# A two-layer decoder trunk: another order for the first chunk, earlier transposes, and tanh ahead of the convolution's activations

**Trace summary.** How to read it: one execution, slowest core, us unless ns; L and a number is a source line. 1 busy time by engine, 2 the same in 40 slices (tenths; PEclk the granted TensorE clock), 3 DMA queues, 4 the chain that set the end, 5 groups by cost and what they waited for, 6 DMA issues and landing times.

```text
span 1368.2 us, 26970 instructions; the slowest of 8 cores (1357.8 to 1368.2 us)
## 1 busy us (share of the span) xinstructions
PE 1103.8 (81%) x8362; PEld 506.3 (37%) x8496; DVE 941.2 (69%) x1242; ACT 899.9 (66%) x1447; POOL 590.4 (43%) x556
## 2 busy tenths in 40 slices
PE   2676877887887768688888888988888889877797
PEld 1323333343444425324334344343343433432243
DVE  3780354535555224379999998998999999988833
ACT  2343345436455233398898898988988989889833
POOL 2000053043152222265565565555655655555556
PEclk9998999999998879699999999999999999998799
DMA  9942251061050480610010010100200200040023
GB/s 206 183 72 52 62 175 33 24 198 56 20 177 17 126 180 16 154 24 10 1 32 2 1 32 2 24 10 1 32 2 1 33 1 1 2 160 26 1 93 154
DMA packets 58233, 82.02 MB, mean 60 GB/s; under 512 B 15568, under 2 KB 44496, under 8 KB 58096
## 3 DMA queue, kind: packets, MB, share of 16 engines
q1 hardware_dynamic: 40640, 61.06, 14.6%
q0 software_dynamic: 17456, 19.24, 9.5%
HBM read 70.04 MB, written 20.45 MB: 66 GB/s over the span
## 4 chain that ended last, share of the span: by engine, by line
PE 34%; ACT 18%; DVE 18%; issue 16%; POOL 5%; SPq 4%; DMA 4%; ACTq 1%; DVEq 0%; another core or an unknown queue 0%; POOLq 0%
PE ps L668 7%; DVE arena L1392 6%; PE ps L837 5%; ACT arena L1138 4%; ACT ps L1153 4%; ACT arena L1147 4%; PE ps L830 4%; SPq L465 4%; DVE arena L1248 3%; PE ps L924 2%; PE ps L936 2%; PE ps L913 2%; PE ps L890 2%; PE ps L787 2%; POOL arena L643 2%
## 5 line engine op out<-in xcount | busy, mean ns | idle before, releaser
L623 POOL TENSOR_TENSOR arena<-arena 128x512 f32<-128x512 f32 (+1 forms) x296 | 373.7, 1263 | 320.8 <-DVE arena L1382 243.2
L1392 DVE TENSOR_TENSOR arena<-arena,ps 128x1024 bf16<-128x1024 f32 (+1 forms) x296 | 355.5, 1201 | 16.4 <-ACT ps L1153 14.7
L1138 ACT ACTIVATE arena<-ps 128x1024 f32<-128x1024 f32 x288 | 292.7, 1016 | 1.0 <-PE ps L896 1.0
L1382 DVE SCALAR_TENSOR_TENSOR arena<-arena 128x512 f32<-128x512 f32 (+1 forms) x296 | 229.5, 775 | 43.0 <-ACT arena L1138 37.7
L1153 ACT ACTIVATE ps<-ps 128x512 f32<-128x512 f32 (+1 forms) x296 | 170.9, 577 | 81.0 <-PE ps L913 36.2
L837 PE MATMUL ps<-arena 128*128 128x512 bf16 (+1 forms) x814 | 200.8, 370 | 19.2 <-DMA arena<-w 9.1
L668 PE MATMUL ps<-arena 128*128 128x512 bf16 (+3 forms) x830 | 176.5, 362 | 35.8 <-ACT arena L1060 16.6
L1147 ACT ACTIVATE arena<-arena 128x512 bf16<-128x512 f32 x288 | 178.9, 621 | 0.1
L936 PE MATMUL ps<-arena 128*64 128x256 bf16 x1152 | 133.2, 291 | 26.4 <-DVE arena L1392 19.0
L668 PEld LDWEIGHTS ps<-arena 128*128 128x128 bf16 x840 | 84.7, 103 | 118.4 <-issue 58.6
L890 PE MATMUL ps<-arena 64*128 64x256 bf16 x1152 | 116.5, 282 | 8.0 <-issue 2.0
(11 more groups left out here) (129 smaller groups left out, 1381.9 us busy)
## 6 DMA issues: line engine op xcount, KB each, us to landing
arena<-x SPq DMA_DIRECT2D x32, 512.0 KB, 5.7
arena<-w POOLq DMA_DIRECT2D x13, 1024.0 KB, 15.6
hd<-arena SPq DMA_DIRECT2D x17, 512.0 KB, 3.0
arena<-hd SPq DMA_DIRECT2D x16, 512.0 KB, 9.8
out<-arena SPq DMA_DIRECT2D x16, 512.0 KB, 2.7
arena<-arena SPq DMA_DIRECT2D x32, 135.0 KB, 3.1
arena<-wout POOLq DMA_DIRECT2D x2, 2048.0 KB, 26.4
x1d<-arena SPq DMA_DIRECT2D x12, 256.0 KB, 2.9
```

What stands on the lines that cost most here:

```text
L623: e.tensor_tensor(out=sx[g % 2][0:p, :, 0:w], in0=e_sb[g % 4][0:p, :, 0, 0:w], in1=e_sb[g % 4][0:p, :, 1, 0:w], op=ALU.add).then_inc(s_s, 1)
L1138: e.activation(out=e_sb[g % 4], in_=zs.rearrange('p (s r q) -> p s r q', s=2, r=2), func=AF.Exp).then_inc(s_e, 1)
L1382: e.scalar_tensor_tensor(out=eb[0:p, :, 1, 0:w], in0=eb[0:p, :, 0, 0:w], scalar=1.0, in1=eb[0:p, :, 1, 0:w], op0=ALU.add, op1=ALU.mult).th ...
L1392: e.tensor_tensor(out=out, in0=e_sb[g % 4][0:p, :, :, 0:w], in1=X.unsqueeze(2).to_broadcast([p, 2, 2, w]), op=ALU.mult).then_inc(s_a, 1)
```

**Starting point.**

| what | before |
|---|---|
| measured, median of 3 | 1370.36 us (1369.84 to 1370.57) |
| the profiled execution's own time | 1369.83 us |
| its span on the slowest core | 1368.2 us |
| TensorE matmul busy | 1103.8 us, 81% |
| VectorE busy | 941.2 us, 69% |
| ScalarE busy | 899.9 us, 66% |
| GpSimd busy | 590.4 us, 43% |

**Task.**

```python
def swa_conv_mixer(h, pos, w_in, sinks, conv_w, conv_b, ln_g, ln_b, w_pw2, w_out):
    b, l, _ = h.shape
    q, k, v, g_a, glu_in, g_b = _split(h @ w_in, AB_SPLITS)
    q = apply_rope(q.reshape(b, l, SWA_HEADS, HEAD_DIM), pos)
    k = apply_rope(k.reshape(b, l, SWA_KV_HEADS, HEAD_DIM), pos)
    v = v.reshape(b, l, SWA_KV_HEADS, HEAD_DIM)
    a = sliding_window_sink_attention(q, k, v, sinks).reshape(b, l, SWA_WIDTH) * jax.nn.silu(g_a)
    u = glu_in[..., :CONV_CHANNELS] * jax.nn.sigmoid(glu_in[..., CONV_CHANNELS:])
    c = jax.nn.silu(layer_norm(causal_depthwise_conv(u, conv_w, conv_b), ln_g, ln_b))
    c = (c @ w_pw2) * jax.nn.silu(g_b)
    return jnp.concatenate([a, c], axis=-1) @ w_out

def reference(...):
    h = jnp.concatenate([meta, x], axis=1)
    ...
    h = h + rms_norm(swa_conv_mixer(rms_norm(h, ab_pre_norm), ...), ab_post_norm)       # layer 0
    h = h + rms_norm(stick_breaking_mixer(rms_norm(h, sb_pre_norm), ...), sb_post_norm) # layer 1
    return h[:, N_META:]
```

**Change tried.** The gated unit's projections of the first chunk now come before its gates ga, and before all of the attention; `ATT0` moves from slot 14 to 22, the weights are loaded in that order, and the transposes of chunk 1 stand among the gated unit's slots. For chunks 0 and 1 the rotary embedding's half-swap is done by ScalarE, which copies four groups of 32 partitions from PSUM (`turn`); VectorE then multiplies twice and subtracts once. In later iterations the transposes of chunk `it + 2` move from `slot_out` to slots of the attention and the convolution, ahead of the shifted copies. In the slots between `slot_ln` and `slot_pw` ScalarE takes the tanh ahead of the convolution's Silu. The tanh has one buffer, `og`, for every chunk.

```diff
--- before.py
+++ after.py
@@ -23,7 +23,7 @@
 
 C_K, C_V, C_Q, C_GLU, C_GA, C_GB = 0, 1, 2, 6, 14, 18
 
-W0_PARTS = [(0, 2), (2, 6), (14, 18), (6, 10), (10, 14), (18, 22)]
+W0_PARTS = [(0, 2), (2, 6), (6, 10), (10, 14), (14, 18), (18, 22)]
 K_ID, K_TRI, K_COMP, K_ONES, K_ONE, K_ID32 = 0, 128, 256, 384, 512, 576
 K_SBM = 608
 LT = T - PAD
@@ -88,7 +88,7 @@
     return PAD if c == 0 else 0
 
 
-ATT0 = 14
+ATT0 = 22
 
 
 def slot_conv(c):
@@ -173,7 +173,7 @@
 def nslots(it):
 
     if it < 0:
-        return 32
+        return 34
     return slot_out(it) + 2 * CH[it][1] if it < NCH else 11
 
 
@@ -184,12 +184,12 @@
     kvq = [('k', 0), ('V', 0)] + [('q', i) for i in range(4)]
     units = [(x, i) for i in range(4) for x in 'ba']
     if it < 0:
-        for t, item in enumerate([('T', b) for b in range(4)] + kvq + [('ga', i) for i in range(4)] + kvq):
+        for t, item in enumerate([('T', b) for b in range(4)] + kvq + units + [('ga', i) for i in range(4)]):
             slots[t].append(item)
         for k in range(4):
-            slots[10 + k].append(('T', 4 + k))
-        for t, item in enumerate(units):
-            slots[ATT0 + 8 + t].append(item)
+            slots[11 + 2 * k].append(('T', 4 + k))
+        for t, item in zip([0, 1, 3, 5, 7, 9], kvq):
+            slots[ATT0 + t].append(item)
     elif it < NCH - 1:
         if it == 0:
             for i in range(4):
@@ -203,8 +203,9 @@
         for s, item in zip(where, late):
             slots[s].append(item)
         if it + 2 < NCH:
-            for k in range(CH[it + 2][1]):
-                slots[slot_out(it) + 2 * k].append(('T', CH[it + 2][0] + k))
+
+            for k, s in zip(range(CH[it + 2][1]), [5, 7, 14, 16] if it > 0 else [4, 5, 10, 12]):
+                slots[s].append(('T', CH[it + 2][0] + k))
     elif it == NCH - 1:
         for k in range(NEARLY):
             slots[5 + k].append(('P', k))
@@ -339,7 +340,7 @@
 
         xfirst = [xin[0], xin[1], hres[1], hres[2]] + [xsecond[:, i, :] for i in range(4)]
         ptmp = [A.f32(512) for _ in range(2)]
-        ths = [ptmp[0]] + [og] * (NCH - 1)
+        th = og
         xs1 = [A.bf16(D) for _ in range(2)]
         x1s = [A.bf16(D) for _ in range(2)]
         junk = A.bf16(D)
@@ -395,6 +396,7 @@
 
         s_pk, s_pv, s_pq, s_pb, s_pa, s_pga, s_pgb = (sem('s_pk'), sem('s_pv'), sem('s_pq'), sem('s_pb'), sem('s_pa'),
                                                       sem('s_pga'), sem('s_pgb'))
+        s_turn = sem('s_turn')
         s_rope, s_radd, s_v, s_th, s_u, s_halo, s_ga, s_gb = (sem('s_rope'), sem('s_radd'), sem('s_v'), sem('s_th'), sem('s_u'),
                                                               sem('s_halo'), sem('s_ga'), sem('s_gb'))
 
@@ -1043,8 +1045,20 @@
                 e.activation(out=cact[:, i, 0:n], in_=zn[i % 2][:, 0:n], func=AF.Silu, scale=vecs[:, V_LNG + i:V_LNG + i + 1],
                              bias=vecs[:, V_LNB + i:V_LNB + i + 1]).then_inc(s_cact, 1)
 
+            def turn(c, r, bk):
+
+                n = dims(c)[3] - dims(c)[2]
+                ac.wait_ge(s_pk if r == 0 else s_pq, c + 1 if r == 0 else 4 * c + r)
+                ac.wait_ge(s_radd, 5 * c + r)
+                for q in range(4):
+                    src = 32 * (q ^ 1)
+                    m_ = e.activation(out=ropeB[32 * q:32 * q + 32, 0:n], in_=bank(bk)[src:src + 32, 0:n], func=AF.Copy)
+                m_.then_inc(s_turn, 1)
+
             def main_work(it, s, kind, i):
                 c = main_chunk(it, s, kind)
+                if kind in 'kq' and c < 2:
+                    turn(c, 0 if kind == 'k' else i + 1, MAIN_BANK[it, s, kind, i])
                 if kind not in ('V', 'b', 'ga', 'gb'):
                     return
                 b0, nb, lo, nt = dims(c)
@@ -1057,7 +1071,7 @@
                     ac.wait_ge(s_pb, 4 * c + i + 1)
                     ac.wait_ge(s_u, 4 * c + i)
                     ac.wait_ge(s_mixa, b0)
-                    e.activation(out=ths[c][:, 0:nt - lo], in_=bank(bk)[:, 0:nt - lo], func=AF.Tanh, scale=0.5).then_inc(s_th, 1)
+                    e.activation(out=th[:, 0:nt - lo], in_=bank(bk)[:, 0:nt - lo], func=AF.Tanh, scale=0.5).then_inc(s_th, 1)
                 elif kind == 'ga':
                     ac.wait_ge(s_pga, 4 * c + i + 1)
                     ac.wait_ge(s_og, b0)
@@ -1090,6 +1104,10 @@
                         conv_out(it, s - slot_conv(it))
                     if s == slot_ln(it):
                         norm_of_conv(it)
+                    if slot_ln(it) < s < slot_pw(it):
+
+                        for kind, i in MAIN[it][s]:
+                            main_work(it, s, kind, i)
                     if s == slot_ln(it) + 1:
                         conv_act(it, 0)
                     elif s == slot_ln(it) + 2:
@@ -1106,8 +1124,9 @@
                         ac.wait_ge(*squared[-1])
                         squared.append((s_sq1, b + 1))
                         e.activation(out=junk, in_=hres[b % 3], func=AF.Square, scale=1.0 / 32.0, accum_out=ss1[:, b:b + 1]).then_inc(s_sq1, 1)
-                for kind, i in MAIN[it][s]:
-                    main_work(it, s, kind, i)
+                if not (0 <= it < NCH and slot_ln(it) < s < slot_pw(it)):
+                    for kind, i in MAIN[it][s]:
+                        main_work(it, s, kind, i)
                 for b in ahead(it, s, 4):
                     square(b)
             ac.wait_ge(s_xn1, NB)
@@ -1203,7 +1222,7 @@
                 dv.wait_ge(s_av, n + 1)
                 dv.wait_ge(s_esink, 1)
                 dv.wait_ge(s_mixa, n)
-                dv.wait_ge(s_u, 4 * (c + 1) if c else 0)
+                dv.wait_ge(s_u, 4 * (c + 1))
                 dv.wait_ge(s_ga, 4 * c + 4)
                 e.tensor_tensor(out=den[:, 0:4 * w].rearrange('p (i q) -> p i q', i=4),
                                 in0=bank(7)[:, 0:4 * w].rearrange('p (i q) -> p i q', i=4),
@@ -1242,18 +1261,23 @@
                 dv.wait_ge(d_cs, 16 * (c + 1))
                 dv.wait_ge(s_radd, 5 * c + r)
                 dv.wait_ge(s_cact, 4 * (c - 1) if c >= 2 else 0)
+                if c < 2:
+
+                    dv.wait_ge(s_turn, 5 * c + r + 1)
+                    dv.wait_ge(s_zk, 1)
+                    e.tensor_tensor(out=ropeA[:, 0:n], in0=bank(bk)[:, 0:n], in1=cs[:, 0, lo:lo + n], op=ALU.mult)
+                    e.tensor_tensor(out=ropeB[:, 0:n], in0=ropeB[:, 0:n], in1=cs[:, 1, lo:lo + n], op=ALU.mult).then_inc(s_rope, 1)
+                    dv.wait_ge(s_rope, 5 * c + r + 1)
+
+                    dst = kT[:, 512 * c + lo:512 * c + lo + n] if r == 0 else qTs[c][:, r - 1, lo:lo + n]
+                    e.tensor_tensor(out=dst, in0=ropeA[:, 0:n], in1=ropeB[:, 0:n], op=ALU.subtract).then_inc(s_radd, 1)
+                    return
                 e.tensor_tensor(out=ropeA[:, 0:n], in0=bank(bk)[:, 0:n], in1=cs[:, 0, lo:lo + n], op=ALU.mult)
                 for q in range(4):
                     src = 32 * (q ^ 1)
                     m_ = e.tensor_tensor(out=ropeB[32 * q:32 * q + 32, 0:n], in0=bank(bk)[src:src + 32, 0:n],
                                          in1=cs[src:src + 32, 1, lo:lo + n], op=ALU.mult)
                 m_.then_inc(s_rope, 1)
-                if c < 2:
-
-                    dv.wait_ge(s_rope, 5 * c + r + 1)
-                    dv.wait_ge(s_zk, 1)
-                    dst = kT[:, 512 * c + lo:512 * c + lo + n] if r == 0 else qTs[c][:, r - 1, lo:lo + n]
-                    e.tensor_tensor(out=dst, in0=ropeA[:, 0:n], in1=ropeB[:, 0:n], op=ALU.add).then_inc(s_radd, 1)
 
             def gained(dst, bk, gcol):
                 return e.tensor_tensor(out=dst, in0=bankbf(bk).rearrange('p (k n) -> p k n', k=8),
@@ -1298,7 +1322,7 @@
                     dv.wait_ge(s_pa, 4 * c + i + 1)
                     dv.wait_ge(s_th, 4 * c + i + 1)
                     dv.wait_ge(s_halo, c + 1)
-                    e.scalar_tensor_tensor(out=ubuf[:, i, 30:30 + n], in0=ths[c][:, 0:n], scalar=1.0, in1=bank(bk)[:, 0:n],
+                    e.scalar_tensor_tensor(out=ubuf[:, i, 30:30 + n], in0=th[:, 0:n], scalar=1.0, in1=bank(bk)[:, 0:n],
                                            op0=ALU.add, op1=ALU.mult).then_inc(s_u, 1)
                 elif kind == 'P':
                     evict(0, i, bk)
```

**Predicted.** Layer 0 has no always busy engine; TensorE stands still at a few places, of which the change moves three. Gains of 12 + 2 + 5 + 3 = 22 us, all on the path, give 1348 us, between 1336 and 1360.

**Outcome.** Change in run time: -1.2%.

The changed kernel takes 0.9877 of the time of the kernel before (95% interval 0.9855 to 0.99), so it is about 16.9 us faster (0.0123 x 1370).

A forecast was written before the change was run, and what follows sets the result against it.

The forecast's parts named there:

- The first chunk: Layer 0's first convolution: with the unit ahead of the attention, the 13.28 us wait for shifted copies goes; 12 us, plus 2.
- The other 2 us of the term: Products after the first chunk's stalls ran slowly, 32 of them taking 10.06 us; 2 us more gained.
- The rotary embedding's half-swap on ScalarE: Layer 0's rotary embedding: VectorE gets some 19 us of room; in chunk 0 no gain, perhaps 1 us of loss.
- The tanh ahead of the Silu: TensorE's 16.6 us of waits for the tanh in four places shrink by a third, 5 us; the norm's chain stays.
- The transposes ahead of the shifted copies: Waits for L1064, 8.9 us in two places, should go; evictions in the attention take 5 us back; 3 us net.
- The slower rival: ScalarE's 40 copies and the transposes hold up every chunk's attention by more than the stalls gave; about 1376 us, slower 0.04.

**Why the prediction was right, and where its terms were not.**

**The main cause.** The changed kernel is 1.2% faster, 1354 us in place of 1370, because the first chunk's gated unit now comes ahead of the attention, so that the four shifted copies its convolution reads are made while the attention runs: on core 4 they are issued from 70.7 us on, ahead of the attention, where before they were issued from 109.7 us on, behind it. With that order alone the kernel took 0.9851 of the time of before (1350.4 against 1370.06 us); with the other three parts and the old order it took 1.0032, slower than before. On core 4 the first convolution started at 103.2 us with the order alone, at 109.0 with the whole change and at 122.2 before, and the 13.4 us that TensorE stood waiting for the copies there are gone.

**The time.** 1348 us was forecast, between 1336 and 1360; about 1354 came. The direction and the range were right, and the sum of 22 us came out at 16 to 17. That the sum came so near is in part luck, since its errors cancelled: the order and the tanh gave about 28 us by themselves, where less than 20 were booked, and the half-swap and the transposes cost about 16 us, where 2 to 3 us of gain were booked.

**The first chunk, forecast at 14 us with the rotary embedding in it.** The mechanism was right: the copies go under the attention. The order by itself gives about 20 us (0.0149 x 1370.06), and on core 4 the first convolution starts 19.0 us earlier with it. The term was too small because only 12 us, less than the wait of 13 us, were counted, in the belief that the attention packs worse without the unit beside it. It did not: the first attention with its projections took 28.3 us with the order alone where attention, projections and unit took 58.8 before with the wait in it, while the stretch ahead of it grew by only 11.5 us (63.4 to 74.9). TensorE's idle time up to the convolution, without the 13.4 us for the copies, is nearly the same (46.1 us before, 45.3 with the order alone). The other 2 us of the term were for products that ran slowly behind the stalls. They are there, though not at the products named, which follow the tanh and are as slow with the order alone: the same 372 products up to the first convolution took 62.7 us before and 57.9 us with the order alone, 4.8 us less on core 4, where the granted clock rose from 0.90 to 0.97, a mean of the levels 1.2 and 2.4 GHz as a share of full speed. On five other cores it is 0.2 to 4.1 us.

**The rotary embedding's half-swap on ScalarE, forecast as room for VectorE and perhaps 1 us of loss.** This step failed. With the half-swap put back on VectorE the kernel took 0.9818 of the time of before, against 0.9883 with it on ScalarE: it costs about 0.6%, 9 us. VectorE did get its room (15.5 us busy of 32.7 in the first attention, against 25.1 of 28.3), but it was not what the stage waited for. The copies come in fours of 2.39 us into one buffer, so VectorE waits for them, and the attention's exponentials queue behind them on ScalarE: TensorE waited 8.8 us for exponentials in that stage, and 2.2 us without the copies, when it waited 3.5 us more for VectorE instead. The stage is 4.4 us longer by it; where the other half of the cost arises stays open. The forecast saw the single buffer, but priced it only for chunk 0, where nothing else runs beside it.

**The tanh ahead of the Silu, forecast at 5 us, a third of TensorE's wait of 16.6 us for it.** The mechanism was right and the size too small: with the tanh alone put behind the Silu again the ratio was 0.9939 against 0.9883, so its place is worth about 8 us (0.0056 x 1370). Nearly all of that is the wait itself. From 100 to 470 us on core 4, TensorE waited 15.1 us for the tanh with only the tanh put back, and 7.6 us in the changed kernel: half of the wait went, where a third was booked.

The 32 products that follow the first of these waits took 7.33 us in the changed kernel and 10.00 us with the order alone, behind a wait of 3.92 us. By engine, the order alone and then the changed kernel, over those products; the granted clock is the third number from the end:

```profile
126.05:135.88 9.83, 9.83 (x32) 3.84 (x33) 3.62 (x6) 2.98 (x5) 0.00 (x0) 0.70 0.01 2
```

```profile
129.92:137.09 7.17, 7.14 (x33) 3.06 (x34) 4.10 (x6) 4.05 (x7) 0.79 (x2) 1.00 0.05 19
```

This is not the tanh's doing alone, as the two kernels differ in the transposes and the half-swap too. With the order alone these products took 8.6 to 10.1 us on all eight cores, with only the transposes put back over 8.7 us on five, with only the tanh put back over 8.7 us on three, and 7.33 us on all eight in the changed kernel, and so with only the half-swap or only the order put back: on every core these products ran at the full clock only with both the tanh ahead and the transposes moved.

**The transposes ahead of the shifted copies, forecast at 3 us net.** This step failed in its sign. The waits for the gate's Silu went, as forecast, and came back (6.8 us) when the transposes alone were put back. But 5 us were booked as the price, and against that same kernel the attentions of chunks 1 and 2 took 5.5 us more each, and the convolution of chunk 1 another 6.7. With the transposes put back the ratio was 0.9829 against 0.9883: the move costs about 0.5%, 7 us. The missed mechanism is order: a transpose stands in TensorE's sequence, its input is scaled on VectorE behind a rotary step, and TensorE stood 8.9 us in three places for it, 3.73 us in the longest. That alone is more than the 6.8 us the move had saved. The price that was booked, evictions of 1225 ns on VectorE, held no such wait.

**The slower rival**, in which ScalarE's copies and the transposes hold up the attention of every chunk, gave 1376 us. Its mechanism is the one that was at work in both losing parts; with the first chunk's old order they outweighed the tanh's gain, 1.0032 of before. It did not decide, because the order gives nearly five times as much as the three other parts take together (1.5% against 0.3%).

The three other parts together cost 0.32% under the new order and 0.32% under the old one. Added up one by one (0.65% and 0.54% lost, 0.56% gained) they would cost 0.63%. The ratios of the single parts are some 0.2 to 0.3% wide on either side, and they come from another chip than the 0.9883 they are compared with, but no interval overlaps that of the 0.9883, so the sign of each is fairly sure and its size only rough. The order and the new sequence of the weights' loads were not parted. TensorE's listed waits up to the first convolution on core 4 name no weights, neither before nor with the order alone, but what the new order would do with the old sequence of loads stays open.

**What to carry to other kernels.**

When a transfer has to follow one engine's result and another stage must wait for it, look for work that needs neither and put it between the two; here that was worth more than all of the work moved between engines. Before moving work off a full engine, look at what the stage waits for last and at what will queue behind the work on its new engine: ScalarE's free time in the sum was no free time in front of an exponential. Time the parts of a change alone: this one held two gains and two losses, and the order alone was at least as fast as the whole (0.9851 of before against 0.9883).

**What the runs showed of the hardware.**

A ScalarE copy of 32 partitions costs as much as one of 128: four copies of 32 x 512 took 2.39 us, 0.60 us each, where a copy of 128 x 512 took 0.597 us; at 400 columns the copies of 32 partitions took 0.495 us, where a tanh of 128 x 400 took 0.504 us (ScalarE, 0 to 110 us, in the changed kernel; L1068 copies V):

```profile
L1055 ACT ACTIVATE arena<-ps 32x400 f32<-32x400 f32 x20 | 9.9, 495 | 17.4 <-PE ps L670 13.2 <-DVE arena L1273 4.0
L1068 ACT ACTIVATE arena<-ps 128x512 bf16<-128x512 f32 x2 | 1.2, 597 | 1.2 <-PE ps L690 1.2
L1074 ACT ACTIVATE arena<-ps 128x400 f32<-128x400 f32 x4 | 2.0, 504 | 2.5 <-PE ps L670 2.5
```

The Trainium skill, page "ScalarE: Activation LUTs", section "What ACT_TABLE_LOAD costs", gives the time of an activation with immediate scale and bias by its elements per lane, 186 ns and 0.833 ns for each, whatever the function; 400 columns would be 519 ns by that, an estimate, and the trace nearly agrees with its 504 ns.

With the gated unit among the first squares, ScalarE changes its tables back and forth there (the rows without a tile are the loads). The changed kernel's chain of waits:

```profile
54.60 1.28 ACT L1074
55.89 0.50 ACT arena L1074
56.40 1.04 ACT arena L990 x2
57.51 1.28 ACT L994
...
59.32 1.28 ACT L1074
...
62.23 1.28 ACT L994
...
64.03 1.28 ACT L1074
```

Five loads of 1.28 us, for the tanh (L1074) and the logarithm of the norm (L994) in turn, stand in 10.7 us of chain, and TensorE waited 1.01, 1.12 and 1.21 us there for the tanh. The number of loads did not grow: from 40 us to the first convolution core 4 makes six in the kernel before and six in the changed one; before, four of them stood between the tanh and the attention's logarithm. The same page of the Trainium skill, section "Table sets: the hidden batching unit", asks to batch activations by table set; the trace agrees that each switch is paid, 1.28 us a load. No run here removed them.
